# Twelve more expert rows summed on VectorE, in a borrowed weight slot

## The diff under test

The weight slot of unit 67 (slot 3) lies empty after step 23 of tile 0 until that unit is loaded. Its first half becomes the accumulator of steps 24 to 30 of tile 0, its second half the scratch of tile 0's squares. The load of unit 67 waits until those squares are done, and later loads queue behind it. `BY_DVE` has twelve more rows: 1, 2, 1, 1, 1, 2, 1 in steps 24 to 30 of tile 0, and one more each in steps 0, 1 and 5 of tile 1. A second fold of tile 0 comes ahead of TensorE's products of step 31.

```diff
+LENT_UNIT = 67
-BY_DVE = [2 if b < 16 else 1 if b < FOLD_AT else 0 for b in range(NBATCH)]
-BY_DVE += [0 if b < 1 else 1 if b < 9 else 2 if b < FOLD_AT else 0 for b in range(NBATCH)]
+BY_DVE = [2 if b < 16 else 1 if b < FOLD_AT else 0 for b in range(NORM_AT)]
+BY_DVE += [0 if b == NBATCH - 1 else 2 if b % 4 == 1 else 1 for b in range(NORM_AT, NBATCH)]
+BY_DVE += [0 if b >= FOLD_AT else 2 if b >= 9 or b % 4 == 1 else 1 for b in range(NBATCH)]
...
-        def acc_of(j):
-            return h2[:, (j + 1) % 2, :]
+        lent = wring[:, LENT_UNIT % WR, :].rearrange("p (t n) -> p t n", t=2)
+        def acc_of(n):
+            return lent[:, 0, :] if FOLD_AT <= n < NBATCH else h2[:, (n // NBATCH + 1) % 2, :]
...
-            return h2[:, 0, :] if j == 0 else sp[:].rearrange("p e n -> p (e n)")[:, 0:D]
+            return lent[:, 1, :] if j == 0 else sp[:].rearrange("p e n -> p (e n)")[:, 0:D]
...
                 if b == FOLD_AT:
-                    before.get("fold", nothing)(j)
+                    before.get("fold", nothing)(b)
...
                 before.get("logits", nothing)(*stages[0])
+                if j == 0 and b == NBATCH - 1:
+                    before.get("fold", nothing)(b)
...
-                        before.get("fold", nothing)(j)
+                        before.get("fold", nothing)(NBATCH + b)
...
+                if n == LENT_UNIT:
+                    sp_q.wait_ge(rs3_ready, 1)
                 sp_q.dma_start(wring[:, n % WR, :], weights[unit]).then_inc(w_in[n % WR], 16)
...
-                    if k == by_dve_before(NBATCH * j):
+                    if k in (0, by_dve_before(FOLD_AT), by_dve_before(NBATCH)):
...
-            def fold(j):
-                acc = acc_of(j)
-                eng.wait_ge(acc_done, by_dve_before(NBATCH * (j + 1)))
+            def fold(n):
+                acc = acc_of(n - 1)
+                eng.wait_ge(acc_done, by_dve_before(n))
```

More of the change, by code:

```diff
@@ L1004, in batch @@
                     s, k = BATCH - by_dve(n) + i, by_dve_before(n) + i
-                    acc = acc_of(j)
+                    acc = acc_of(n)
                     row = row_of(BATCH * n + s)[:, D:2 * D]
```

## What the kernel has to compute

```python
h = rmsnorm(x0); proj = h @ w_in
y_a = (b_a * causal_dwconv(c_a * u_a)) @ w_branch_a
y_b = stick_breaking_attention(q, k, v) @ w_branch_b
x1 = x0 + (sigmoid(gate_a) * y_a + sigmoid(gate_b) * y_b) @ w_out
h2 = rmsnorm(x1)
idx, gate = product_key_topk(h2)              # 8 heads x 16 experts a token
act = gelu(einsum('td,ted->te', h2, u_tab[idx]))
x2 = x1 + einsum('te,ted->td', gate * act, v_tab[idx])
out = rmsnorm(x2)[:, 16:]
```

## The kernel as it stood

| | |
|---|---|
| time, median of three runs | 1692.2 us (1691.59 to 1693.65) |
| the profiled execution: its time, its span | 1691.05 us, 1689.3 us |
| busy TensorE / VectorE / ScalarE / GpSimd | 1515.5 / 1200.3 / 344.5 / 647.3 us |
| DMA | 647.17 MB, mean 383 GB/s |
| chain that ended last | PE 58%, DMA 26%, DVE 10% |

### One profiled run, no edit

One profiled execution on the slowest core, in us unless ns is written; L12 is line 12 of the kernel. 1 busy time (PEld: TensorE's weight loads), 2 busy tenths in 40 slices (PEclk: granted clock), 3 DMA queues, 4 the chain that ended last, 5 costly groups with the idle time before them and its releaser, 6 DMA issues.

```text
span 1689.3 us, 17697 instructions
## 1 busy us (share of the span) xinstructions
PE 1515.5 (90%) x5988; PEld 928.6 (55%) x5988; DVE 1200.3 (71%) x3423; ACT 344.5 (20%) x990; POOL 647.3 (38%) x520
## 2 busy tenths in 40 slices
PE   8998899999997999999989998989998777778877
PEld 7887566656673566677767554544553233323333
DVE  0302777987756778888888677777778777777765
ACT  1312111221112334332111211211111111111111
POOL 0000323433423333433433345544546445455450
PEclk9999999999998999999999999999999999998898
DMA  7557999989999999999999999999999999999994
GB/s 300 175 199 262 383 421 379 388 338 371 421 420 421 415 366 356 388 347 409 421 421 421 400 418 421 421 420 421 421 421 422 421 419 421 422 419 414 412 417 192
DMA packets 91739, 647.17 MB, mean 383 GB/s; under 512 B 10240, under 2 KB 12288, under 8 KB 13696
## 3 DMA queue, kind: packets, MB, share of 16 engines
q0 software_dynamic: 73728, 536.90, 77.5%
q1 hardware_dynamic: 15584, 103.37, 15.7%
q10 hardware_dynamic: 2336, 5.77, 0.9%
HBM read 643.90 MB, written 2.10 MB: 382 GB/s over the span
## 4 chain that ended last, share of the span: by engine, by line
PE 58%; DMA 26%; DVE 10%; POOL 2%; ACT 2%; issue 2%; DVEq 0%; ACTq 0%
PE py L1309 24%; DMA rows<-table,idx 18%; DMA front<-table,idx 8%; PE pf L1095 6%; PE px L1273 4%; DVE rows L975 3%; PE pf L1164 3%; PE pf L1214 2%; PE pf L1087 2%; PE pf L1126 2%; PE px L1244 2%; PE pf L1228 2%; PE pf L1109 2%; PE px L1140 2%; PE pf L1175 1%
## 5 line engine op out<-in xcount | busy, mean ns | idle before, releaser
L555 POOL DMA_INDIRECT rows<-table,idx x440 | 552.7, 1256 | 924.4 <-PE py L1309 627.5
L1309 PE MATMUL py<-rows,diag 128*128 128x512 f32 x1460 | 697.2, 630 | 113.4 <-ACT diag L573 113.4
L1309 PEld LDWEIGHTS py<-rows,diag 128*128 128x128 f32 x1460 | 287.4, 201 | 483.2 <-issue 325.7
L975 DVE CUSTOM_DVE_ANT_0 rows<-rows,h 128x1024 f32<-128x1024 f32 x348 | 411.3, 1222 | 86.0 <-DMA rows<-table,idx 85.1
L573 ACT ACTIVATE g_exp<-g_arg 128x4 f32<-128x4 f32 (+1 forms) x130 | 26.6, 205 | 881.5 <-DVE g_arg L987 881.5
L1309 PE MATMUL py<-front,diag 128*128 128x512 f32 x288 | 135.6, 621 | 26.9 <-ACT diag L573 26.9
L573 ACT ACTIVATE diag<-ident,coef 128x128 f32<-128x128 f32 x437 | 141.9, 391 | 84.2 <-DVE coef L991 83.6
L1095 PE MATMUL pf<-front,wring 128*128 128x144 f32 (+1 forms) x640 | 148.0, 389 | 2.5 <-DVE front L809 2.5
L975 DVE CUSTOM_DVE_ANT_0 rows<-rows,front 128x1024 f32<-128x1024 f32 x92 | 110.1, 1222 | 38.0 <-DMA rows<-table,idx 37.7
L555 POOL DMA_INDIRECT front<-table,idx x72 | 93.6, 1299 | 81.8 <-PE py L1309 47.9
L1095 PEld LDWEIGHTS pf<-front,wring 128*128 128x128 f32 x640 | 99.6, 190 | 44.2 <-issue 3.8
(11 more groups left out here) (162 smaller groups left out, 1504.3 us busy)
## 6 DMA issues: line engine op xcount, KB each, us to landing
wring<-weights SPq DMA_DIRECT2D x96, 1024.0 KB, 8.8
rows<-table,idx POOLq DMA_INDIRECT x440, 16.0
x<-x ACTq DMA_DIRECT2D x4, 512.0 KB, 7.5
front<-xT ACTq DMA_DIRECT2D x1, 1536.0 KB, 8.2
front<-table,idx POOLq DMA_INDIRECT x72, 20.7
sk_sb<-sk SPq DMA_DIRECT2D x1, 1024.0 KB, 18.4
out<-h ACTq DMA_DIRECT2D x2, 512.0 KB, 7.8
front<-xT SPq DMA_DIRECT2D x1, 576.0 KB, 4.3
```

The lines of the kernel that those rows point to most:

```text
L555: nc.gpsimd.indirect_dma_start(out=row_of(SEL * j + at), out_offset=None, in_=table, in_offset=bass.IndirectOffsetOnAxis(ap=idx[:, j % 2, ...
L975: ins = dve.tensor_tensor_reduce(out=row[:, 0:D], in0=row[:, 0:D], in1=h2_of(j), scale=1.0, scalar=0.0, op0=ALU.mult, op1=ALU.add, accum_o ...
L1309: ins = mm(py[:, 512 * half:512 * half + 512], diag[:, BATCH * u + s, :], row[:, D + 512 * half:D + 512 * half + 512], start=False, stop=F ...
```

## On the chip

New time over old: 0.994, so faster.

The changed kernel takes 1682.2 us, median of six runs (1679.7 to 1683.2), against 1691.9 us of the kernel before in the same runs: ratio 0.994, 95% interval 0.9931 to 0.995, 9.7 us less. The profiled execution took 1681.62 us, its span 1679.9 us.

The account below looks back on a forecast made before the run. TensorE was taken to bound 537 to 780 us, DMA the time after, with VectorE limiting most changed steps. Of 19.5 us, 7 us were counted for the rows, plus at most 1 us for the later load: 1684.5 us, range 1676 to 1692.

Parts of the forecast that it names:

- Twelve rows at 1.765 us less a fold: Batches 24 to 30 and tile 1: 21.2 us off TensorE less 1.72 us for a second fold; 7 us counted.
- VectorE becomes the limit in most of these steps: Steps with moved rows, before 780 us: VectorE pays 1.285 us per row, 15.4 us in all, and sets the pace.
- The later load of the weights: Unit 67 and those queued behind it move from the full DMA stretch around 512 us; at most 1 us gained.
- a row transfer of 21.95 us: Full DMA stretch around 512 us: TensorE was said to wait out this whole transfer.
- What is won before 780 us lasts to the end: DMA is full from 780 us, so TensorE's earlier gain should last, up to 24 us of unused transfer time.
- The rival: Extra sums delay VectorE's attention step; loop through ScalarE grows about 1 us in eight batches: 1697 us; slower 0.12.

## Review

### Why the prediction was right, and where a step of it was not

The prediction was 1684.5 us (1676 to 1692), faster; 1682.2 us was measured, 9.7 us less than before. The main cause is the one named: expert rows leave TensorE in a stretch where it set the pace (busy for all of 575 to 780 us before) while DMA moved less than it could. With eleven of the twelve rows moved and the weight load left at its old time, the kernel took 1683.8 us, 7.1 us less than before (4.9 to 9.5). The later load of the weights gives most of the rest, about 2.4 us (0.8 to 4.1). In what follows a step is one batch of four rows, and the fold is the product by which TensorE adds VectorE's sum to its own.

- *Twelve rows at 1.765 us less a fold, 19.5 us, if TensorE stayed the limit; VectorE will not let it, count a third to a half, 7 us.* The size came out, 7.1 us for eleven rows, but partly by luck, since the sum has no term for TensorE's clock. In the two traces where step 24 keeps its four rows, these took 9.58 and 8.83 us, at a mean granted clock of 0.74 and 0.81 of the full one; in the four traces with three rows there, these took 5.32 to 5.42 us, the full speed. That is 2.4 us in the changed kernel beyond the row itself; whether the moved row brings it or chance is not shown. Without it the steps with moved rows gained 5.3 of the 19.5 us, about a quarter. The trace shows where the rest went. TensorE was never idle from 575 to 660 us before and is idle for 5.7 of those 85 us now, and the waits end on VectorE's attention operation (`sp`) or on the diagonal that follows VectorE's coefficients. The chain through step 25 of the changed kernel (start us, us, what) shows why:

```profile
529.38 14.09 DMA rows<-table,idx
...
543.50 1.23 DVE rows L983
...
546.29 1.30 DVE wring L1021
...
547.61 1.28 DVE wring L1021
...
549.09 0.70 DVE hit L962
...
549.81 0.77 DVE hit L966 x2
...
552.47 0.29 DVE sp L857
552.77 1.13 DVE rows L983
...
558.90 0.41 ACT diag L581
```

  VectorE gets the last row of the step at 543.5 us. The two sums of rows (`wring` L1021, 2.6 us) and the top-k pieces (`hit`) stand on VectorE ahead of `sp`, and the next dot products behind it: TensorE waits 2.32 us for `sp` and 2.54 us for the diagonal.

- *VectorE becomes the limit in most of these steps.* This was too broad. Steps 27 and 28 of tile 0 and step 5 of tile 1, one row each, gained 1.5, 1.7 and 1.3 us of the 1.77 us that a row takes on TensorE. The loss sits in a few places: step 25 became 1.8 us longer though two rows had left TensorE; step 26 gained 0.1 us, as its products ran at a lower clock (0.79 on average, 7.00 us instead of 5.42); step 29 gained 0.4 us of 3.5; and steps 0 and 1 of tile 1 gained 0.2 us of 3.5 together (step 0 gained 1.7, step 1 gave back 1.5). Step 30's row paid for the second fold. With the second row of steps 25 and 29 put back on TensorE the kernel took 1680.2 us (ratio 0.9939, 0.9925 to 0.9953), no slower than the change, and each of the two steps became 1.3 us shorter in the trace, the time VectorE takes for one sum: these two rows bring nothing. Step 29 then took 10.08 us against 11.80 before the change, so its first row gave its whole price; step 25 took 11.25 against 10.79, so there not even one row paid.

- *The later load of the weights is worth at most 1 us.* This term was sized too small, as far as the runs tell: with that wait alone added to the kernel before, the time fell by 2.4 us (0.8 to 4.1). From 505 to 545 us DMA is full; one weight unit of 1 MB less let one more row of the gather through (13.64 instead of 12.58 MB), and at 421 GB/s 1 MB is 2.5 us. TensorE's step 24, which waited for those rows, began 21.2 instead of 23.9 us after the fold ahead of step 23. The prediction also took a row transfer of 21.95 us in the chain for time that TensorE waits out; in the kernel before TensorE was idle for 3.12 us ahead of step 23's products and for 5.82 us ahead of step 24's, and worked in between. The Trainium skill ("DMA: Bandwidth & Descriptors", section "Issuing engines are not separate DMA queues") says that transfers started by different engines run on the same 16 DMA engines and interleave. The traces agree: SyncE's weights and GpSimd's rows took 25.2% and 75.8% of the engines' time before and 18.9% and 82.1% with the later load, 420 GB/s in both.

- *What is won before 780 us lasts to the end, because DMA is full from there.* This held. At the fold of tile 1 the changed kernel is 10.3 us ahead in the traces (915.62 against 925.95 us), and 9.4 us at the end. It moves the same 647.17 MB, and by the GB/s it wins 11.7 of the 24.7 us of transfer time that were missing between 575 and 780 us. That these were unused time was too simple: DMA's busy share there was 0.95 and 0.96 before, so most of them are transfers that ran slower than 421 GB/s.

- *The rival: VectorE's extra sums lengthen the loop through attention, and the time rises to 1697 us.* The delay took place, but only two of the ten steps that have more rows on VectorE grew longer (25, and 1 of tile 1), not eight; those two gave back 3.3 us. By its own terms, eight steps at about 1 us each, the rival's time would have been 1700 us.

Not settled by the times: how much of the gain belongs to the three rows of tile 1. Without them, the nine of tile 0 and the later load took 1684.1 us; the three are worth 1.9 us by the medians, 3.2 us by the ratios, and in the traces 1.5 us in their own steps. The row of step 0 seems to bring nothing: in the trace with eleven rows, where that row stays on TensorE, steps 0 and 1 took 25.57 us together, against 26.25 with the change. In the changed kernel TensorE reaches step 1 earlier and then waits 2.48 us for `sp`. No run moves the other eleven rows with the later load kept.

### What to carry to other kernels

Work moved between two engines pays by the step, not by the sum: look, step by step, at what the engine that receives it has ahead of the operation that the giving engine waits for, and give it more only where that leaves room. Here a second row in a step with the top-k piece cost 1.3 us, while single rows elsewhere gave up to their whole price. And add up neighbouring steps: what one step gains the next can give back as a wait, as 1.5 of 1.7 us went here. And in a stretch where DMA is full, look for transfers that are not needed yet: a load that is pushed past the stretch makes room for those that are waited for.

### What was not expected of the hardware

A short wait of TensorE can cost twice, if the clock falls behind it. After the waits of 2.32 and 2.54 us in steps 25 and 26, three rows took 7.00 us instead of 5.42. TensorE's granted clock just then, in the kernel after:

```profile
548.00:559.00 11.00, 6.49 (x32) 4.12 (x30) 10.31 (x28) 1.37 (x5) 4.18 (x4) 1.00 1.01 419
559.00:567.00 8.00, 7.65 (x20) 3.83 (x21) 7.86 (x22) 3.31 (x8) 3.50 (x2) 0.79 1.02 415
```

TensorE was busy for 6.49 of the 11 us ahead, and the mean granted clock of the next 8 us was 0.79, a mix of its two levels, 1.2 and 2.4 GHz. A single wait of 3.38 us ahead of step 24 in the same run had no such price (5.42 us), while in the kernel before a wait of 5.82 us at that place was followed by four rows in 9.58 us instead of 7.06. Nor does the length of one wait decide it: in step 1 of tile 1 a wait of 2.48 us for `sp` was followed by eight products in 2.33 us, and in the kernel with one row in steps 25 and 29 a wait of 2.47 us at the same place by the same eight in 4.01 us, at a mean granted clock of 0.78. The Trainium skill ("TensorE: Matmul & The Clock Gate", section "HAM oscillation — how this bites in real kernels") describes waits for DMA after which the next products start at the low clock; the 9.58 us after the wait for rows, at a mean granted clock of 0.74, agree, and the 7.00 us show the same after waits for VectorE.
